# Decoder step on eight cores: conversions issued after evictions, norm weights loaded as rows, window copies moved to the feed-forward stage

### What does this kernel compute?

```python
def rmsnorm(x, g):
    return x * lax.rsqrt(jnp.mean(x * x, axis=-1, keepdims=True) + RMS_EPS) * g

def merge_out(h, o_fox, o_dil, w_gate, b_gate, w_o_fox, w_o_dil, w_out):
    g_fox, g_dil = jnp.split(jax.nn.sigmoid(h @ w_gate + b_gate), 2, axis=-1)
    return (g_fox * (o_fox @ w_o_fox) + g_dil * (o_dil @ w_o_dil)) @ w_out

def finish_layer(x, m, g_post_mix, g_pre_ffn, g_post_ffn, w_gate_up, w_down):
    x = x + rmsnorm(m, g_post_mix)
    return x + rmsnorm(swiglu(rmsnorm(x, g_pre_ffn), w_gate_up, w_down), g_post_ffn)

# m = merge_out of paged "forgetting" attention (8 heads) and dilated-window attention
# (3 groups x 4 heads) on h = rmsnorm(x, g_pre_mix) @ w_in; the new keys and values are outputs.
# The window caches are outputs too, shifted by the 8 new tokens:
k_alls = [jnp.concatenate([win_k[g], k_d[:, :, g]], axis=1) for g in range(N_GROUPS)]
win_rows = [k_alls[g][:, -buf_lens[g]:] for g in range(N_GROUPS)]     # and the same of v
```

### Which lines change?

Three edits. On ScalarE and VectorE the splitting of the next heavy slab into `hi` and `lo` is issued after the jobs of the slab, not before them. The two norm weights are loaded as one row each (2 x 8 KB), and eight new jobs `spread` broadcast them to 40 rows by a matmul with a row of ones and a ScalarE copy out of PSUM. The eight DRAM-to-DRAM copies are issued at slabs 126, 132, ..., 168 instead of 14, 17, ..., 35.

```diff
-COPY_AT = {14 + 3 * n: n for n in range(len(COPIES))}
+COPY_AT = {S_UP + 6 + 6 * n: n for n in range(len(COPIES))}
...
     PRE[S_UP].append(("mid", 0))
+    for n in range(8):
+        JOBS[S_OUT + 1 + n if n < 4 else S_UP + 3 * n].append(("spread", n))
...
# SyncE
+                if s == S_Y + 4:
+                    for to, name in ((g_post, "g_post"), (g_postf, "g_postf")):
+                        sp.dma_start(to[0:1], I[name]).then_inc(norm_ld, 16)
                 if s == S_OUT + 9:
-                    for to, name in ((x_own, "x_own"), (g_post, "g_post"), (g_postf, "g_postf")):
-                        src = I[name] if name == "x_own" else I[name].partition_broadcast(N).rearrange("p o n -> p (o n)")
-                        for rows in (slice(0, OWN), slice(OWN, N)):
-                            sp.dma_start(to[rows], src[rows]).then_inc(late_ld[1], 16)
+                    for rows in (slice(0, OWN), slice(OWN, N)):
+                        sp.dma_start(x_own[rows], I["x_own"][rows]).then_inc(late_ld[1], 16)
...
# GpSimd
-            pool.wait_ge(late_ld[1], 96)
             for kind, g in (("out", g_post), ("down", g_postf)):
                 for j in range(3):
                     c = slice(W * j, W * j + W)
+                    pool.wait_ge(free["B"], ORD["B", ("spread", j if kind == "out" else 4 + j)] + 1)
                     pool.wait_ge(nat_done, PI[kind, j] + 1)
...
# TensorE
+            def spread_norm(n):
+                pe.wait_ge(norm_ld, 32)
+                take("B", ("spread", n))
+                row = (g_post, g_postf)[n // 4][0:1, W * (n % 4):W * (n % 4) + W]
+                mm(ps[0:N, B_B, :], ones[0:1, 0:N], row, start=True, stop=True).then_inc(full["B"], 1)
...
# ScalarE
+            def spread_norm(n):
+                act.wait_ge(full["B"], ORD["B", ("spread", n)] + 1)
+                copy((g_post, g_postf)[n // 4][:, W * (n % 4):W * (n % 4) + W], ps[0:N, B_B, :]).then_inc(free["B"], 1)
...
# ScalarE, and the same move on VectorE
             for s in range(SLABS + 1):
-                while ahead < min(s + 2, SLABS - 1):
-                    ahead += 1
-                    split(ahead)
                 if s in (5, 6):
                     prompt_hi(s - 5)
                 if s in COPY_AT:
                     copy_window(COPY_AT[s])
...
                 for kind, n in (JOBS[s - 1] if s else []) + PRE[s]:
                     if kind in work_of:
                         work_of[kind](n)
+                while ahead < min(s + 2, SLABS - 1):
+                    ahead += 1
+                    split(ahead)
...
# VectorE, mid
-                dve.wait_ge(late_ld[1], 96)
+                dve.wait_ge(late_ld[1], 32)
+                dve.wait_ge(free["B"], ORD["B", ("spread", 3)] + 1)
```

More of the change, by code:

```diff
@@ L326, in number @@
                 banks = "AB"[n % 2]
+            if kind == "spread":
+                banks = "B"
             if kind == "wturn":
@@ L474, in build @@
         late_ld = sems("late_ld", 2)
+        norm_ld = sem("norm_ld")
         sq_ok, ss_mm, root_ok, hown_ok, hcls_ok = [sem(x) for x in ("sq_ok", "ss_mm", "root_ok", "hown_ok", "hcls_ok")]
@@ L1195, in _ @@
                        "fnew": fox_new, "fprob": fox_prob, "dnew": dil_new, "dprob": dil_prob, "vunit": values, "pscore": prompt_scores,
-                       "pturn": prompt_turn, "pv": prompt_values, "mturn": merged_turn, "hturn": hidden_turn, "mid": mid}
+                       "pturn": prompt_turn, "pv": prompt_values, "mturn": merged_turn, "hturn": hidden_turn, "mid": mid, "spread": spread_norm}
             for s in range(SLABS):
@@ L1480, in _ @@
                        "pturn": prompt_turn, "vunit": values, "pv": prompt_values, "oturn": sample_heads, "pout": prompt_heads, "sigm": all_gates, "mturn": merged_turn,
-                       "msq": square, "mid": mid, "hturn": hidden_turn, "fsq": last_square}
+                       "msq": square, "mid": mid, "hturn": hidden_turn, "fsq": last_square, "spread": spread_norm}
             prompt_rows()
@@ L1839, in _ @@
                         work_of[kind](n)
+                while ahead < min(s + 2, SLABS - 1):
+                    ahead += 1
+                    split(ahead)
             s3 = misc[0:N, M_S3:M_S3 + 1]
             last = slice(3 * W, DM)
+            dve.wait_ge(free["B"], ORD["B", ("spread", 7)] + 1)
             dve.wait_ge(nat_done, PI["down", 3] + 1)
```

### What did one profiled run look like?

One profiled execution on the slowest core, in us unless ns is written; L12 is line 12 of the kernel. 1 busy time (PEld: TensorE's weight loads), 2 busy tenths in 40 slices (PEclk: granted clock), 3 DMA queues, 4 the chain that ended last, 5 costly groups with the idle time before them and its releaser, 6 DMA issues.

```text
span 969.4 us, 10546 instructions; the slowest of 8 cores (961.6 to 969.4 us)
## 1 busy us (share of the span) xinstructions
PE 707.6 (73%) x4498; PEld 323.1 (33%) x4498; DVE 204.3 (21%) x290; ACT 169.2 (17%) x270; POOL 109.2 (11%) x128
## 2 busy tenths in 40 slices
PE   2696999979999998794764576666666666666664
PEld 0123667747666666561211121111111111111111
DVE  3841433224344322210110021111111111000001
ACT  1511312123322321210310120000000000000010
POOL 2730030005200121000310100000000000000000
PEclk9788999989999999797999889999999999999999
DMA  9999699999999999988999999999999999999994
GB/s 282 335 336 315 207 271 309 276 306 328 305 300 327 326 334 319 337 279 303 334 348 251 358 339 339 337 341 333 344 338 347 329 345 341 340 339 341 343 333 180
DMA packets 49416, 307.66 MB, mean 317 GB/s; under 512 B 7269, under 2 KB 7509, under 8 KB 16533
## 3 DMA queue, kind: packets, MB, share of 16 engines
q1 hardware_dynamic: 38650, 271.23, 84.1%
q0 software_dynamic: 8160, 24.84, 8.9%
q10 hardware_dynamic: 2560, 10.91, 3.4%
HBM read 298.52 MB, written 12.63 MB: 321 GB/s over the span
## 4 chain that ended last, share of the span: by engine, by line
DMA 62%; PE 30%; DVE 3%; ACT 2%; issue 2%; POOL 1%; SPq 0%; DVEq 0%; ACTq 0%
DMA raw<-in_w 56%; PE ps L883 10%; PE ps L868 4%; PE ps L870 4%; PE ps L869 4%; DMA x_ctx<-in_x_ctx 2%; DMA gates<-in_b_gate 2%; DMA kv<-in_cache_fox_v,idx 2%; PE ps L986 1%; DVE sums_ctx L1543 1%; DMA out_kv_own<-v_own 1%; PE ps L1084 1%; PE ps L990 1%; POOL x_ctx L743 1%; PE ps L1006 1%
## 5 line engine op out<-in xcount | busy, mean ns | idle before, releaser
L883 PE MATMUL ps<-raw,m_st 128*40 128x512 f32 x832 | 203.0, 611 | 117.6 <-DMA raw<-in_w 115.2
L883 PE MATMUL ps<-raw,h_own 128*40 128x512 f32 x544 | 141.1, 646 | 29.6 <-DMA raw<-in_w 14.6
L883 PEld LDWEIGHTS ps<-raw,m_st 128*40 128x40 f32 x832 | 46.1, 118 | 264.3 <-DMA raw<-in_w 144.2
L883 PE MATMUL ps<-raw,hid_st 128*40 128x512 f32 x352 | 84.4, 599 | 49.3 <-DMA raw<-in_w 49.3
L868 PE MATMUL ps<-h_ctx_hi,hi 128*128 128x264 f32 x384 | 113.4, 295 | 0.0
L870 PE MATMUL ps<-h_ctx_hi,lo 128*128 128x264 f32 x384 | 110.9, 289 | 0.0
L869 PE MATMUL ps<-h_ctx_lo,hi 128*128 128x264 f32 x384 | 110.7, 288 | 0.0
L1517 DVE TENSOR_TENSOR lo<-raw,hi 128x1024 fp32r<-128x1024 f32 x48 | 56.6, 1221 | 122.3 <-ACT hi L1216 122.3
L868 PEld LDWEIGHTS ps<-h_ctx_hi,hi 128*128 128x128 f32 x384 | 74.4, 194 | 3.8 <-issue 3.8
L869 PEld LDWEIGHTS ps<-h_ctx_lo,hi 128*128 128x128 f32 x384 | 74.5, 194 | 0.0
L870 PEld LDWEIGHTS ps<-h_ctx_hi,lo 128*128 128x128 f32 x384 | 74.1, 193 | 0.0
(11 more groups left out here) (288 smaller groups left out, 537.1 us busy)
## 6 DMA issues: line engine op xcount, KB each, us to landing
raw<-in_w SPq DMA_DIRECT2D x252, 1024.0 KB, 33.0
kv<-in_win_k POOLq DMA_DIRECT2D x6, 512.0 KB, 10.3
kv<-in_win_v POOLq DMA_DIRECT2D x6, 512.0 KB, 13.9
out_win_k<-kv ACTq DMA_DIRECT2D x6, 448.0 KB, 6.9
out_win_v<-kv ACTq DMA_DIRECT2D x6, 448.0 KB, 11.8
x_ctx<-in_x_ctx SPq DMA_DIRECT2D x1, 2112.0 KB, 20.3
out_win_k<-in_win_k ACTq DMA_DIRECT2D x4, 512.0 KB, 8.9
out_win_v<-in_win_v ACTq DMA_DIRECT2D x4, 512.0 KB, 9.7
```

The costliest lines, as they stand in the source:

```text
L883: ins = mm(ps[LO * i:LO * i + N, b_, :], st[:, k, :], w[:, 2 * u + i, :], start=k < k0 + 2, stop=k >= k1 - 2)
```

### How fast was the old version?

| | before |
|---|---|
| median of 3 executions (lowest to highest) | 970.34 us (970.14 to 971.1) |
| the profiled execution: its time / its span | 971.2 us / 969.4 us (slowest core) |
| spans of the 8 cores | 961.6 to 969.4 us |
| mean granted TensorE clock, the two dies | 0.955 and 0.960 |
| TensorE busy | 707.6 us (73%) |
| VectorE / ScalarE / GpSimd busy | 204.3 / 169.2 / 109.2 us |
| moved by DMA | 307.66 MB, mean 317 GB/s |
| chain that ended last | DMA 62% (of the span 56% slab loads), TensorE 30% |

### Did it help?

| | before | after |
|---|---|---|
| median of five executions each (lowest to highest) | 971.1 us (970.14 to 989.97) | 994.04 us (993.32 to 994.6) |
| ratio after / before, 95% interval | | 1.02 (1.0118 to 1.0282) |
| span of the profiled execution | 969.4 us | 992.7 us (slowest core) |
| TensorE busy | 707.6 us | 751.7 us |
| moved by DMA | 307.66 MB | 307.02 MB |

The change made the kernel slower.

What follows compares the result with a forecast made beforehand. The prediction took slab loads by DMA to bound the kernel from 470 us on, with TensorE nearly full between stalls before that. Its sum was 970.3 + 12.5 - 6.5 - 9 = 967.3 us, predicted as 967 us, 959 to 976.

Steps and rivals of the forecast that it cites:

- The tail is bound by DMA: From 470 us on, slab loads bound the kernel: DMA engines always busy at 340 GB/s, TensorE a third free.
- The 4.19 MB of copies cost about 12.5 us: Copies moved into the part bound by DMA: nearly all of their 12.5 us is added to the end.
- I take 6.5 us off: Norm loads leave the part bound by DMA: 4.7 us of lost rate and 1.9 us for 0.64 MB saved.
- Together I take 9 us: Mixed part: fewer copies competing with slabs and evictions no longer queued behind conversions shorten TensorE stalls, 9 us saved.
- the 15 us that the prediction held to be at stake: Mixed part: the 15 us at stake in TensorE's stalls, of which the prediction took 9 us as gain.
- The way to end slower: Full TensorE (210 to 360 us) and later gathers cut mixed gain to 2 us, copies cost fully: 974 us; slower overall 0.35.

### Why was the prediction wrong?

The prediction was 967 us against 970.3: the eight DRAM-to-DRAM copies, moved into the part bound by DMA, +12.5 us, the norm loads out of it -6.5 us, the part before it -9 us. Measured were 994.04 us on a chip where some cores ended late at a lower granted TensorE clock, and 970.05 us on another, where none did and the kernel before takes 963.5 us. Below, the mixed part is what lies ahead of the first matmul of the `y` stage, the tail what follows to the end; stage times are medians over the eight cores.

- **The tail is bound by DMA: right.** In the changed kernel without the copies the slab loads have 99.5% of the engines' time from 560 to 715 us, at 341 GB/s.
- **"The 4.19 MB of copies cost about 12.5 us": mis-sized, and this turned the sign.** They cost 26.6 us: where no core is late the changed kernel takes 970.05 us, without the copies 943.4 us. The 12.5 us are the share of engine time that the copies' own packets took in their queue. That share is only one side: beside copies every slab packet takes longer too, 90.9% of 155 us for 44.89 MB where 99.5% had served 52.76 MB without them, 7% more per byte. With the copies replaced by reads of the same bytes the kernel took 956.9 us, replaced by writes 960.3 us, and in every case the bytes read from DRAM and written to it add up to 52.2 to 52.8 MB in the same 155 us. So the bound counts DRAM traffic, about 340 GB/s per core, and a DRAM-to-DRAM copy uses it twice; 4.19 MB read and 4.19 MB written at 340 GB/s would be 24.7 us, an estimate. Whether the memory sets this limit or the DMA engines do, which might be held twice as long by such a copy, no run separates. The Trainium skill ("HBM Reference", Specifications (TRN2)) gives a limit on the memory's side, some 358 GB/s per core where two cores share a memory domain; the trace agrees with a limit per core, at 340 GB/s, while no run here shows that two cores share it.
- **"I take 6.5 us off" for the norm loads: about right.** With the copies early and the new order of conversions, the tail takes 498.6 us with the norm weights loaded as rows and 503.1 us with broadcast loads: 4.5 us, and 5.0 us by the whole time.
- **"Together I take 9 us" in the mixed part: half of it.** Where no core is late the `y` stage begins at 441.3 us and not at 458.8, 17.5 us earlier, which is more than the 15 us that the prediction held to be at stake. Moving the copies alone does all of this (441.0 us). The new order of conversions alone gives 8 us (450.9 us), but nothing on top: with either edit alone the wait of 6.7 us for `kT_u` on core 0 is gone. So the copies cost 18 us where they stood (11 us with the new order of conversions, 452.1 against 441.3) and 26.6 us where they went. That their early cost was priced too low for the same reason as the cost in the tail was not shown.
- **The way to end slower was named wrongly.** The gain of the mixed part was not swallowed by the later part of it; it was twice as large, and the tail took back more.
- **The granted clock was left out, a term put at nothing.** Of the 23 us between 994.04 and 971.1 some 20 come from it, by the difference between the late cores and the others (992.7 and 972.5 us for the slowest of each). On four cores of the profiled execution it was 0.81 from 110 to 250 us, between the two levels of 1.2 and 2.4 GHz (0.5 and 1.0 in the profile), while TensorE was busy 49.52 of 50 us from 150 to 200; one of these cores did 362 matmuls there where one at 1.00 did 421. They began `y` at 460.7 to 463.4 us and ended at 987 to 993 us, the other four at 442.5 to 444.6 and at 969 to 973 us. The tails of both groups are alike, 526 to 530 us. All that the mixed part had gained was lost on the late cores. The Trainium skill ("TensorE: Matmul & The Clock Gate", Seeing it yourself) tells of a peak-current limit that holds a die at 13/16 of the clock; 13/16 is the 0.81 of the trace, but here two cores of each die had it and the two others not.

The main cause of the outcome where no core is late, shown by the runs, is the copies: 26.6 us in the part bound by DRAM traffic against 17.5 us saved in the mixed part and 4.5 us saved by the norm rows. These sum to 4.6 us where 6.5 were measured (970.05 - 963.5); the other 2 us were not traced. In the 994.04 us the low clock adds some 20 us to it, the larger part of the 23 us there.

Why the low clock delayed cores in all five executions on one chip and in none of six on the other stays open. In five of those six one or two pairs of cores had a mean clock of 0.92 to 0.93 and yet ended with the rest; in which part of the span they had it is not on record. The fall does not belong to the change alone: on the three chips of the experiments the kernel before had late cores in 25 of 37 executions, 7 to 21 us above its others. A full TensorE alone does not bring it: the changed kernel on the chip where no core was late, and the one with only the copies moved, were as full from 100 to 300 us in their profiled executions, with a clock of 0.99 to 1.00 on every core. Two pauses of TensorE put into the mixed part did not exclude it: one of four executions had mean clocks of 0.79 to 0.82 on four cores. What was shown is where it costs: the same 0.81 from 560 to 700 us, in the kernel without copies, left two cores at 938.5 and 941.3 us, where those at 0.99 to 1.00 ended at 936.0 to 941.2.

### What carries over to other kernels?

In a stage that streams from DRAM at its full rate, price a DRAM-to-DRAM copy by the bytes read plus the bytes written, and not by its queue's share of engine time; here 4.19 MB, counted twice, cost 26.6 us beside loads at 340 GB/s. Two edits that cure the same stall do not add up: moving the copies gave 18 us, the order of conversions 8 us, both together 17.5 us. A stage that fills TensorE has no slack for a lower granted clock, so a gain won by filling it can be lost again in executions where the chip grants 0.81.

### What did the runs show of the hardware?

The DMA engines' busy share does not tell how fast they move data: it was 0.99 to 1.00 from 560 to 700 us at 341 GB/s without the copies and at 310 GB/s with them. Reading two 8 KB rows and spreading them on the chip in place of loads broadcast to 40 rows moves only 0.64 MB less, about 1.9 us at 340 GB/s, an estimate, but saved some 5 us of the tail. The level of 0.81 came and went on pairs of cores (0 and 1, 4 and 5 in the changed kernel; 2 and 3 in the kernel without copies), while their neighbours on the same die stayed at 1.00 in the same stretch.
